# A gated linear recurrence in a two-layer backbone: exponentials and products at the head of a step, the next forget gate at its tail

### What does this kernel compute?

```python
qc, lf, vc = chunks(q), chunks(logf), chunks(v)
kc = -jnp.expm1(lf)
bcum = jnp.cumsum(lf, axis=3)
...
chunk_kv = jnp.einsum("bhnsk,bhnsv->bhnkv", kc * jnp.exp(blast - bcum), vc)
...
dec, kv = xs
return dec[..., None] * S + kv, S
...
o_inter = jnp.einsum("bhntk,nbhkv->bhntv", qc * jnp.exp(bcum), s_starts)
```

### What does the change do?

At the head of a step stand now the query projection (TensorE), the two exponentials (ScalarE), and the products em·k, kh and qp (VectorE) of job a. The forget gate's projection, sigmoid and key of a job from 4 on move from the head of the step to the tail of the step before; its logarithm and scan follow at the middle of the step, ahead of the first filler. The first four jobs keep projection and sigmoid where they were. As qp is now written before the last reader of the buffer two jobs back is through, the queries get a third buffer. Long removed blocks are cut here; they stand in the functions above.

```diff
-    K.qp = [A.tile(f"qp{i}", [128, GT], BF16) for i in range(2)]
+    qp = [A.tile(f"qp{i}", [128, GT], BF16) for i in range(2)]
...
+    K.qp = qp + [A.tile("qp2", [128, GT], BF16)]
...
 def pe_step(K, l, s):
     if b is not None:
         pe_TR(K, l, b)
-    if f is not None:
+    if f is not None and f < 4:
         pe_F(K, l, f)
+    if a is not None:
+        pe_Q(K, l, a)
     if b is not None:
         pe_KV(K, l, b, 0)
...
         pe_SC(K, l, b)
         pe_KV(K, l, b, 1)
-    if a is not None:
-        pe_Q(K, l, a)
     pe_fill(K, l, s, 1)
...
+    if 4 <= s + 3 < NJ:
+        pe_F(K, l, s + 3)
     pe_fill(K, l, s, 2)
...
+def act_forget(K, l, J):
+    act, S = K.act, K.S
+    act.wait_ge(S["pf"], (l, J))
+    if J >= 2:
+        act.wait_ge(S["em"], (l, J - 2))
+    act.e.activation(out=K.sg_t[J % 2][:], in_=K.ps[K.bank[("F", l, J)]][:], func=AF.Sigmoid).then_inc(*S["sig"].up((l, J)))
...
 def act_step(K, l, s):
+    if a is not None:
+        act.wait_ge(S["scan"], (l, a))
...
+        act.e.activation(out=K.e1[a % 2][:], in_=K.sg_t[a % 2][:], func=AF.Exp).then_inc(*S["e1"].up((l, a)))
...
+        act.e.activation(out=K.em_t[:], in_=K.sg_t[a % 2][:], func=AF.Exp, scale=-1.0).then_inc(*S["em"].up((l, a)))
     if b is not None:
         act.wait_ge(S["tr"], (l, b))
...
+    if f is not None and f < 4:
+        act_forget(K, l, f)
     if f is not None:
...
+        act.e.activation(out=K.lf_t[:], in_=K.sg_t[f % 2][:], func=AF.Ln, scale=K.omlt[:, l, dr * 2 + p:dr * 2 + p + 1],
+                         bias=K.lbt[:, l, dr * 2 + p:dr * 2 + p + 1]).then_inc(*S["lnf"].up((l, f)))
     act_fill(K, l, s, 0)
...
+    if 4 <= s + 3 < NJ:
+        act_forget(K, l, s + 3)
     act_fill(K, l, s, 2)
...
+def dve_forget(K, l, J):
+    dve, S = K.dve, K.S
+    p, dr, g = JOBS[J]
+    dve.wait_ge(S["sig"], (l, J))
+    if J >= 2:
+        dve.wait_ge(S["kp32"], (l, J - 2))
+    dve.e.tensor_scalar(out=K.k_t[J % 2][:], in0=K.sg_t[J % 2][:], scalar1=K.omn[:, l, dr * 2 + p:dr * 2 + p + 1],
+                        scalar2=K.omlt[:, l, dr * 2 + p:dr * 2 + p + 1], op0=ALU.mult, op1=ALU.add).then_inc(*S["k"].up((l, J)))
...
+def dve_keys(K, l, J):
+    dve, S = K.dve, K.S
+    endc = 31 if JOBS[J][1] == 0 else 0
+    dve.wait_ge(S["em"], (l, J))
+    dve.wait_ge(S["k"], (l, J))
+    dve.e.tensor_tensor(out=K.em_t[:], in0=K.em_t[:], in1=K.k_t[J % 2][:], op=ALU.mult).then_inc(*S["kp32"].up((l, J)))
+    dve.wait_ge(S["kp32"], (l, J))
+    dve.wait_ge(S["e1"], (l, J))
+    if J >= 2:
+        dve.wait_ge(S["tr"], (l, J - 2))
+    dve.e.tensor_tensor(out=chunks(K.kh[J % 2][:]), in0=chunks(K.em_t[:]), in1=apx(K.e1[J % 2][:, endc:endc + 1], [[32, 16], [0, 32]]), op=ALU.mult).then_inc(
+        *S["kh"].up((l, J)))
+    dve.wait_ge(S["pq"], (l, J))
+    if J >= 3:
+        dve.wait_ge(S["out"], (l, J - 3, 1))
+        dve.wait_ge(S["score"], (l, J - 3, 1))
+    dve.e.tensor_tensor(out=K.qp[J % 3][:], in0=K.ps[K.bank[("Q", l, J)]][:], in1=K.e1[J % 2][:], op=ALU.mult).then_inc(*S["qp"].up((l, J)))
...
 def dve_step(K, l, s):
     if a is not None:
         dve_vm(K, l, a)
+        dve_keys(K, l, a)
     if b is not None:
         dve_states(K, l, b, 0)
...
     if f is not None:
+        if f < 4:
+            dve_forget(K, l, f)
+        dr = JOBS[f][1]
+        dve.wait_ge(S["lnf"], (l, f))
+        dve.wait_ge(S["k"], (l, f))
+        dve.e.tensor_tensor_scan(out=by_dir(dr, K.sg_t[f % 2][:]), data0=mp(K, "rmask"), data1=by_dir(dr, K.lf_t[:]), initial=0.0, op0=ALU.mult, op1=ALU.add).then_inc(
+            *S["scan"].up((l, f)))
     dve_fill(K, l, s, 0)
...
+    if 4 <= s + 3 < NJ:
+        dve_forget(K, l, s + 3)
     dve_fill(K, l, s, 2)
```

More of the change, by code:

```diff
@@ L842, in pe_SC @@
             tsl = slice(ti * 128, ti * 128 + 128)
-            i = pe.e.matmul(K.ps[4 + hh][:, tsl], lhsT=K.kp[J % 2][hp, tsl], rhs=K.qp[J % 2][hp, tsl], start=True, stop=True)
+            i = pe.e.matmul(K.ps[4 + hh][:, tsl], lhsT=K.kp[J % 2][hp, tsl], rhs=K.qp[J % 3][hp, tsl], start=True, stop=True)
         i.then_inc(*S["score"].up((l, J, hh)))
@@ L879, in pe_out @@
                 csl = slice(tile * 128 + j * 32, tile * 128 + j * 32 + 32)
-                i = pe.e.matmul(K.ps[6][:, csl], lhsT=sap, rhs=K.qp[J % 2][:, csl], start=False, stop=(j == (3 if dr == 0 else 0)))
+                i = pe.e.matmul(K.ps[6][:, csl], lhsT=sap, rhs=K.qp[J % 3][:, csl], start=False, stop=(j == (3 if dr == 0 else 0)))
         i.then_inc(*S["out"].up((l, J, u)))
@@ L1240, in act_step @@
         act.e.activation(out=K.whb[:], in_=cp(K, f"caw{l}", 31, 31), func=AF.Copy).then_inc(*S["whb"].up(l))
+    if a is not None:
+        act.wait_ge(S["scan"], (l, a))
+        if a >= 2:
+            act.wait_ge(S["kh"], (l, a - 2))
+            act.wait_ge(S["dk"], (l, a - 2))
+        act.e.activation(out=K.e1[a % 2][:], in_=K.sg_t[a % 2][:], func=AF.Exp).then_inc(*S["e1"].up((l, a)))
+        if a:
+            act.wait_ge(S["kh"], (l, a - 1))
+            act.wait_ge(S["kp"], (l, a - 1))
+        act.e.activation(out=K.em_t[:], in_=K.sg_t[a % 2][:], func=AF.Exp, scale=-1.0).then_inc(*S["em"].up((l, a)))
     if b is not None:
@@ L1251, in act_step @@
         act.e.activation(out=K.sqb[:], in_=K.o_acc[:, GS[JOBS[d][2]]], func=AF.Square).then_inc(*S["osq"].up((l, d)))
+    if f is not None and f < 4:
+        act_forget(K, l, f)
     if f is not None:
[L1253 to L1256, removed]
+        p, dr, g = JOBS[f]
+        act.wait_ge(S["sig"], (l, f))
+        if f:
+            act.wait_ge(S["scan"], (l, f - 1))
+        act.e.activation(out=K.lf_t[:], in_=K.sg_t[f % 2][:], func=AF.Ln, scale=K.omlt[:, l, dr * 2 + p:dr * 2 + p + 1],
+                         bias=K.lbt[:, l, dr * 2 + p:dr * 2 + p + 1]).then_inc(*S["lnf"].up((l, f)))
     act_fill(K, l, s, 0)
@@ L1264, in act_step @@
         act.e.activation(out=K.o_acc[:, GS[JOBS[c][2]]], in_=K.ps[6][:], func=AF.Copy).then_inc(*S["oacc"].up((l, c)))
[L1265 to L1281, removed]
     if a is not None:
@@ L1578, in dve_step @@
         dve_states(K, l, b, 1)
[L1579 to L1597, removed]
     dve_fill(K, l, s, 1)
```

### Where does the old version spend its time?

How to read it: one execution, slowest core, us unless ns; L and a number is a source line. 1 busy time by engine, 2 the same in 40 slices (tenths; PEclk the granted TensorE clock), 3 DMA queues, 4 the chain that set the end, 5 groups by cost and what they waited for, 6 DMA issues and landing times.

```text
span 2781.2 us, 35770 instructions; the slowest of 8 cores (2766.6 to 2781.2 us)
## 1 busy us (share of the span) xinstructions
PE 2351.9 (85%) x11809; PEld 1051.6 (38%) x12024; DVE 1358.1 (49%) x1882; ACT 974.3 (35%) x1399; POOL 819.7 (29%) x865
## 2 busy tenths in 40 slices
PE   0468876689999999999976887677889999999998
PEld 0233333333344444444433433333334444444443
DVE  0458877667533622221244787766763362222125
ACT  0466667432222321011137666753222233101111
POOL 1441111137654411011142211213765442101112
PEclk9879988978999999999988999799999999999999
DMA  9411143123432356333333213323343134433333
GB/s 205 50 18 19 19 64 50 24 35 34 88 31 31 76 69 82 37 31 39 72 105 44 33 19 49 50 30 44 31 91 31 31 76 46 44 37 31 39 42 121
DMA packets 263107, 143.56 MB, mean 52 GB/s; under 512 B 183696, under 2 KB 247952, under 8 KB 261904
## 3 DMA queue, kind: packets, MB, share of 16 engines
q0 software_dynamic: 237296, 95.80, 29.3%
q1 hardware_dynamic: 25632, 45.47, 5.2%
HBM read 218.15 MB, written 18.87 MB: 85 GB/s over the span
## 4 chain that ended last, share of the span: by engine, by line
PE 61%; DVE 18%; issue 9%; ACT 7%; DMA 2%; POOL 1%; DVEq 1%; another core or an unknown queue 1%; ACTq 0%; POOLq 0%
PE ps L716 39%; PE ps L1088 11%; DVE acc L1463 5%; PE ps L1046 4%; PE ps L1028 2%; DMA wp<-ada_w 2%; DVE wk L1661 1%; ACT Sbd L1132 1%; PE ps L617 1%; DVE ntmp L695 1%; DVE PT L1577 1%; PE ps L795 1%; DVEq L54 1%; ACT L1270 1%
## 5 line engine op out<-in xcount | busy, mean ns | idle before, releaser
L716 PE MATMUL ps<-h,wp 128*128 128x512 bf16 x6122 | 1480.1, 394 | 212.5 <-POOL h L640 36.4
L716 PEld LDWEIGHTS ps<-h,wp 128*128 128x128 bf16 x6272 | 615.4, 100 | 1012.2 <-issue 394.5
L1811 DVE TENSOR_TENSOR act<-ps,sil 128x512 bf16<-128x512 f32 x176 | 121.3, 691 | 483.3 <-PE ps L716 474.0
L1372 ACT ACTIVATE sil<-ps 128x512 f32<-128x512 f32 x176 | 104.6, 597 | 643.4 <-PE ps L716 643.3
L1360 ACT ACTIVATE sg<-ps 128x512 f32<-128x512 f32 x256 | 152.9, 597 | 455.3 <-PE ps L716 326.6
L1088 PE MATMUL ps<-act,wp 128*128 128x512 bf16 x1381 | 304.1, 379 | 5.5 <-DVE act L1811 4.1
L547 POOL DMA_DIRECT2D wp<-ffn_w x104 | 94.5, 914 | 628.3 <-PE ps L716 486.4
L1749 DVE SCALAR_TENSOR_TENSOR x<-ps,mod,x 128x512 f32<-128x512 f32 x192 | 144.0, 750 | 241.9 <-PE ps L1088 191.9
L1088 PEld LDWEIGHTS ps<-act,wp 128*128 128x128 bf16 x1408 | 137.5, 98 | 171.1 <-issue 5.9
L1463 DVE SCALAR_TENSOR_TENSOR acc<-upad,cpk_sb,acc 128x512 f32<-128x512 f32 x240 | 181.4, 756 | 22.6 <-DVE acc L1463 0.9
L1729 POOL TENSOR_TENSOR mt<-mt,pr 128x512 f32<-128x512 f32 x96 | 138.3, 1441 | 146.2 <-DVE pr L1704 145.4
(11 more groups left out here) (169 smaller groups left out, 2415.4 us busy)
## 6 DMA issues: line engine op xcount, KB each, us to landing
wp<-ada_w POOLq DMA_DIRECT2D x24, 1024.0 KB, 8.6
wp<-ffn_w POOLq DMA_DIRECT2D x88, 256.0 KB, 5.2
wp<-w_in POOLq DMA_DIRECT2D x76, 256.0 KB, 6.7
x<-xT SPq DMA_DIRECT2D x64, 256.0 KB, 12.6
wp<-ffn_w POOLq DMA_DIRECT2D x16, 704.0 KB, 6.9
xs<-x SPq DMA_DIRECT2D x4, 2048.0 KB, 6.3
x<-xs SPq DMA_DIRECT2D x4, 2048.0 KB, 11.6
yT<-yb SPq DMA_DIRECT2D x32, 256.0 KB, 2.8
```

Source lines behind the costliest of these rows:

```text
L716: i = K.pe.e.matmul(K.ps[bank][:], lhsT=wt[:, off + kc * step:off + kc * step + 128], rhs=K.h[:, kc, GS[g]], start=(kc == 0), stop=(kc == ...
L1372: act.e.activation(out=K.sil[u % 2][:], in_=K.ps[2 * (u % 2)][:], func=AF.Silu).then_inc(*S["fsil"].up((l, hf, jj, g)))
L1811: dve.e.tensor_tensor(out=K.ffa[:, jj, GS[g]], in0=K.ps[2 * (u % 2) + 1][:], in1=K.sil[u % 2][:], op=ALU.mult).then_inc(*S["fact"].up((l, ...
```

### How fast was the old version?

| | before |
|---|---|
| median of 3 runs, us | 2782.43 (2778.41 to 2805.66) |
| profiled execution: time, us | 2782.41 |
| profiled execution: span of the slowest core, us | 2781.2 |
| PE busy, us (share) | 2351.9 (85%) |
| DVE busy, us (share) | 1358.1 (49%) |
| ACT busy, us (share) | 974.3 (35%) |
| POOL busy, us (share) | 819.7 (29%) |

### What was predicted before the run?

The prediction took TensorE and VectorE to share the limit. Of 69.6 us of TensorE waits saved, half would return as other waits, a gain of about 35 us: 2782 - 35 = 2747 us, range 2700 to 2795.

### What happened to the run time?

Run time went up by 3.2%.

The changed kernel is slower: 1.0315 times the time of before, 95% interval 1.0209 to 1.042. In three of its five executions the cores of one die or of both ran at a much lower granted clock; these are left out here and in all that follows, and the two others took 2871.63 and 2875.05 us against 2780.42 us (median) for the kernel before. The loss is about 90 us where a gain of 35 us was forecast.

The account below looks back on a forecast made before the run.

Parts of the forecast that it names:

- a gain of 35 us: Whole kernel: 69.6 us of TensorE waits saved, half returning as other waits, taking 2782 us to 2747 us.
- The waits of TensorE for the query and the key product (69.6 us): TensorE, whole execution: 43.9 us for the query product plus 25.7 us for the key product; most expected to go.
- Exponentials and products at the head: Head of the step: about 1.2 us of exponentials on ScalarE before the transposed-key copy, 2.0 us of products on VectorE.
- half of the 69.6 us comes back: Allowance for other waits, as TensorE and VectorE stay near four fifths busy; leaves a gain of about 35 us.
- What the change adds lies at the head of the step: Added cost placed only at the step's head: about 1.2 us on ScalarE and about 2.0 us on VectorE.
- The strongest way to slower: VectorE waits 1.89 us, products delay state chain 2.0 us: 125 us over 32 jobs, some 2837 us; slower by >1%: 0.14.
- TensorE and VectorE share the limit: Layer 1, recurrence with convolution: TensorE busy 80.05 us of 100, VectorE 81.59, each waiting about a fifth for the other.

### Why was the prediction wrong?

The main cause of the loss is ScalarE's order; it makes some 65 to 70 of the 90 us. Twice a step ScalarE's state copies (Sbd) wait for VectorE's state scans, and in its order ScalarE can do nothing else meanwhile. The kernel before filled that time: the sigmoid stood ahead of the first copies, logarithm and exponentials between the first and the second. The change put the exponentials to the head of the step and the sigmoid with a table load to the tail of the step before, so that all of them now run between one step's second copies and the next copy of the transposed keys. So ScalarE first idles (229.8 us at the copies against 125.6 before: 126.1 against 57.0 at the second, 103.7 against 68.6 at the first) and then makes VectorE idle, which waits 115.2 us for the sigmoid (31.6 before); VectorE's way from a step's second state scan to the first of the next takes 19.9 us on average, 17.5 before. It is shown by moving only the second copies, with the decays behind them, to the end of the step in the changed kernel: 2871 to 2806 us, with that way back at 17.3 us, while the same move in the kernel before made it 0.7% slower. ScalarE's work itself hardly grew: 982.4 us busy against 974.3.

The other 20 to 25 us lie in VectorE's own order. From a step's first state scan to its second VectorE takes 9.0 us on average, 8.4 before, and the move of the copies left that at 9.1: 0.6 to 0.7 us in each of 32 jobs. The forget scan (1.23 us) now stands there in place of the key (0.52 us); with the head of the change alone, where both stand there, it is 9.5 us. No run moved the forget scan back alone, so this part is read from the timelines and not shown by an experiment.

The Trainium skill says in "PSUM — Partial Sum Buffer", section "Engine vs sequencer instructions", that ScalarE's queue is strictly first in, first out. This case's trace agrees: the key product that ScalarE's copy kp reads was written by 1729.05 us, and kp began at 1750.58 us, behind the copies that had waited 7.80 us for the scan.

Point by point:

- *The waits of TensorE for the query and the key product (69.6 us) would mostly go.* Right: 5.6 us are left. But removing a wait gains only if no other engine is the next to be late, and here ScalarE was.
- *Exponentials and products at the head cost about 1.2 and 2.0 us, and half of the 69.6 us comes back.* This is the step that failed. It priced the moved operations by their own durations, and not by the wait of their engine that they move across: where 35 us of waits were allowed to come back, ScalarE stood 104 us longer at its state copies and VectorE 84 us longer for the sigmoid. The products that should start early came 5.3 us after their exponentials on average, 3.6 before the change. The head alone, without the tail, took 2827 us, some 47 us more than before.
- *What the change adds lies at the head of the step.* The tail was put at nothing, without a reason; this is part of the same failure. The sigmoid (0.60 us) with a table load (1.28 us) moved in front of the transposed keys' copy. The tail alone, without the head, took 2816 and 2830 us, 1.5% more. The Trainium skill gives 2.66 us for a switch of tables in "ScalarE: Activation LUTs", section "What ACT_TABLE_LOAD costs", of which 1.28 us are the load and the rest a drain. Here the measurement decides: the activation started 1.30 us after its load began (1751.69 to 1752.99 us), and the load began 0.02 us after the activation before it ended (at 1751.67 us), so there is no such drain on either side of it.
- *The strongest way to slower: VectorE stands at the head for the query projection, the products delay the state chain, and the kernel takes 2837 us.* The direction came true, the mechanism did not: VectorE waited 12.7 us in all, four times, for that projection. Nor did the 2.0 us of products at the head delay the state chain by themselves: with only the second copies moved they still stood there, and the way from one step's scans to the next's was as short as before (17.3 against 17.5 us).
- *TensorE and VectorE share the limit, both four fifths busy.* As read, but the missing fifth was taken for slack that a wait less could use. ScalarE, 63% busy in the same 100 us of layer 1 (1550 to 1650 us), was left out, though the two wait for it in turn.

Two readings of the waits after the change were wrong as well. With the transposed keys copied ahead of the exponentials, TensorE's wait for them fell by 30 us and the kernel took 2875 us, no less than the changed kernel's 2872. With the key product's input k_t written later, VectorE's wait for the sigmoid fell by 88 us and the kernel took 2860 us, 12 us less. Neither wait set the time; that for the transposed keys stayed at 94.4 us even where the moved second state copies gave 65 us back.

Open is what the change would cost or gain in an order of ScalarE that is good for both kernels. With the second copies late the kernel before is itself at about 2805 us, with a new wait of 58.2 us at kp, the copy of the key product, which may hide a gain; there the two kernels differ by less than their intervals.

### What carries over to other kernels?

Before an operation is moved, look in its engine's order for the instruction that waits for another engine, and ask what it costs on the other side: here work ahead of the stand was hidden in it, and the same work behind it came on top for the engine that waited. A large row of waits shows who sees the delay, not who makes it; move the wait that stands first in the turn, and see whether the others shrink and the time with them. A move that frees one engine needs a control in the old kernel, since the same move may cost there.

### What did the runs show of the hardware?

TensorE's granted clock fell with its busy share. In the stretch from 1550 to 1650 us the mean granted clock is 0.88 with TensorE busy for 75.48 us, in the kernel before 0.95 with 80.05 us. In one step of the changed kernel, TensorE had waited 5.73 us, and its next eight matmuls took 3.57 us at a granted clock of 0.50 (from 1751.80 to 1755.40 us); eight of the same shape took 1.89 us at 1.00, after 1.13 us of waiting, in the kernel before (from 1632.20 to 1634.20 us). These are its two levels, 1.2 and 2.4 GHz. The convolution's matmuls, whose number did not change, show it over the whole execution. In the groups by line (us busy, mean ns), first the kernel before:

```profile
L904 PE MATMUL ps<-uhi,dgh 128*128 128x512 bf16 x248 | 97.2, 392 | 0.3 <-issue 0.2
```

then the changed one:

```profile
L905 PE MATMUL ps<-uhi,dgh 128*128 128x512 bf16 x248 | 102.7, 414 | 0.0
```

With the other two lines of the convolution that is 306.1 us against 290.5: 15.6 us of busy time more for the same work. How much of the loss this makes was not measured; it is not to be added to the waits.
